# Attention rewritten in pipelined steps with a row maximum, x loaded beside the first projections

### What is the reference?

```python
xn = rms_norm(h, norm_w)
q, k, v, z_attn, z_ssd, xbc, dt_raw, gate_logits = split(xn @ w_in)
q, k = partial_rope(q, positions), partial_rope(k, positions)   # first 32 of 128 dims
for g, (window, d) in enumerate(((128, 1), (512, 4), (2048, 16))):   # 8 heads in each group
    scores = where(valid, q_blk @ k_blk.T * 128 ** -0.5, -inf)       # blocks of 128 queries, stride d
    m = max(scores); p = exp(scores - m); den = sum(p)
    out[g], lse[g] = (p @ v_blk) / den, m + log(den)
attn = sum(softmax(lse, over g) * out)
y_attn = (attn * silu(z_attn)) @ w_attn_br
y_ssd = rms_norm(ssd(conv(xbc), dt_raw) * silu(z_ssd)) @ w_ssd_br
merged = gates[0] * y_attn + gates[1] * y_ssd
return rms_norm(h + merged @ w_out)
```

### What does the change do?

The blocks of x are loaded into four buffers, the own half first, and the eight za projections (now token by token, kept in DRAM) stand between the transposes; the root of each row's mean square is taken on POOL by a power, and the scaling moves from DVE to ACT. The time steps dt come before attention. Attention is twelve steps (a pair of heads and a group). In each, the projections of this step alternate with the blocks of the step before, and a block is spread over three turns: scores, transpose of P, P times V. Queries are on the partitions: DVE adds the mask and takes the row maximum, ACT takes the exponential with its row sum, PE transposes P, ACT copies it, and each group's unscaled output goes to DRAM with its maximum and sum. Another 32 merges (MERGES) load the three groups' outputs, weigh and add them. The last blocks and merges run in the history slots. For the rope, a DMA swaps the two halves of 16 rows, and DVE does two products and a sum; the matmuls that summed are gone. The keys of history of group 0 are 128 columns in place of 512. Q, K and V have two buffers each. At the end, the last norm's root is also a power on POOL.

```diff
+def step_slots(st):
+
+    hb, g = STEPS[st]
+    q = [("q", st, 0), ("q", st, 1)]
+    k = [("k", st, 0, "own"), ("k", st, 1, "own")]
+    if g == 2:
+        k = [("k", st, 0, "hist"), ("k", st, 0, "own"), ("k", st, 1, "hist"), ("k", st, 1, "own")]
+    else:
+        k = [("k", st, 2, "hist")] + k
+    nb = {2: 16, 1: 12, 0: 9}[g]
+    return q + k + [("v", st, b0, min(4, nb - b0)) for b0 in range(0, nb, 4)]
...
+def start_sequence():
+
+    seq = [("xt", i) for i in range(4)]
+    for n in range(4):
+        seq += [("slot", ("za", n, 0)), ("xt", 4 + n)]
+    for n in range(4):
+        seq += [("slot", ("za", n, 1)), ("xt", 8 + 2 * n), ("xt", 9 + 2 * n)]
+    return seq + [("tables",), ("dt",)]
+
+
+def merge_entries(k):
+
+    out = []
+    if 0 <= k - 2 < 32:
+        out.append(("merge2",) + MERGES[k - 2])
+    if 0 <= k - 1 < 32:
+        out.append(("merge1",) + MERGES[k - 1])
+    if k < 32:
+        out.append(("merge0",) + MERGES[k])
     return out
 
...
+def attn_sequence():
+
+    seq, mk, rope = [], 0, None
+    for st in range(12):
+        slots = step_slots(st)
+        n = len(slots)
+        done_blocks = 0
+        for i, s in enumerate(slots):
+            seq.append(("slot", s))
+            if rope:
+                seq.append(("rope", rope))
+            rope = s if s[0] in "qk" else None
+            if st == 0 and i == 2:
+                seq.append(("dt to token major",))
+            if st:
+                upto = (2, 3, 4, 6, 7, 8, 9, 10)[i] if st == 11 else -(-8 * (i + 1) // n)
+                while done_blocks < upto:
+                    seq.append(("blk", 8 * (st - 1) + done_blocks))
+                    done_blocks += 1
+            if st > 3 or (st == 3 and i >= n):
+                hb, g = STEPS[st]
+                if g != 2 and i % 2 == 1 and mk < 8 * hb:
+                    seq += merge_entries(mk)
+                    mk += 1
...
+def hist_sequence(mk):
+
+    seq = []
     for k, s in enumerate(HS):
         seq.append(("slot", s))
         if s[2] == 0:
             seq.append(("halo", s[1]))
-        if k == 2:
-            seq.append(("dt to token major",))
         if k >= 2:
             seq.append(("tr", HS[k - 2]))
+        if k < 8:
+            seq.append(("blk", 90 + k))
+        elif k >= 9 and mk < 34:
+            seq += merge_entries(mk)
+            mk += 1
         if k >= 3 and HS[k - 3][2] == 4:
...
+    def x_load(i):
+        if i >= 4:
+            SP.wait_ge(*ev.at("x scaled", i - 4))
+        tb = XORDER[i]
+        SP.dma_start(out=m.xin[i % 4], in_=m.x[tb * 128:(tb + 1) * 128, :]).then_inc(*ev.sig("x_landed%d" % (i % 4), "xin", i, by=16))
...
+                SP.wait_ge(*ev.at("xT", 15))
+            if n >= 2:
+                SP.wait_ge(*ev.at("roped", ROPES[n - 2]))
+            for i, ct in enumerate(cts(s)):
+                v = qk_view(m, s, ct)
+                r_, m_ = v.shape[1], v.shape[2]
+                for a, b in ((0, 16), (16, 0)):
+                    SP.dma_start(out=m.swp[n % 2][a:a + 16, i * 512:i * 512 + r_ * m_].rearrange("p (r m) -> p r m", r=r_), in_=v[b:b + 16, :, :],
+                                 ).then_inc(*ev.sig("swapped%d" % (n % 2), "swap", s, by=16))
+        elif e[0] == "blk":
+            if e[1] >= 2:
+                o_store(e[1] - 2)
...
+    def x_transpose(i):
+        pb = 4 + 2 * (i % 2)
         psb = bank(pb, 2).bitcast(BF16)
-        PE.wait_ge(*ev.at("x scaled", tb))
-        wait_bank(pb)
...
-    def rope(k, tiles):
-        PE.wait_ge(*ev.at("roped sin", k))
-        wait_bank(*[4 + j for j in range(len(tiles))])
-        for j in range(len(tiles)):
-            PE.matmul(out=bank(4 + j)[0:32, :], lhsT=m.I32m, rhs=m.qcs[0:32, 0, j * 512:(j + 1) * 512], start=True, stop=False)
-            ins = PE.matmul(out=bank(4 + j)[0:32, :], lhsT=m.R32, rhs=m.qcs[0:32, 1, j * 512:(j + 1) * 512], start=False, stop=True)
-            free[4 + j] = ("rope stored", k)
-        ins.then_inc(*ev.sig("rope_summed", "rope", k))
...
-                PE.wait_ge(*ev.at("rope stored", [x for x in QKS if x[2:4] == (hb, g)][-1]))
-            nq, si = 128 - q0, nb % 2
-            sbk, obk = bank(4 + si), bank(6 + si)
-            wait_bank(4 + si)
-            for pc in range(npc):
-                for hh in range(2):
...
-                    PE.matmul(out=sbk[:, col:col + nq], lhsT=m.ident, rhs=m.masks[:, pc * 128 + q0:(pc + 1) * 128],
-                              start=(pc == 0 and hh == 0), stop=False, skip_group_check=True)
-            for pc in range(npc):
-                kb_ = blk - pc
-                for hh in range(2):
-                    col = (pc * 2 + hh) * nq
...
-                    idx += 1
-            for pc in range(npc):
-                ins = PE.matmul(out=obk[:, 256:256 + w2], lhsT=m.ones_b[:, :], rhs=pt[:, pc * w2:(pc + 1) * w2], start=False, stop=(pc == npc - 1),
-                                skip_group_check=True)
-            ins.then_inc(*ev.sig("attended", "pv", nb))
-            free[6 + si] = ("acc", nb)
...
+    def scores(n):
+        st, hb, g, r, j = block_of(n)
+        p = st % 2
+        wait_bank(5)
+        PE.wait_ge(*ev.at("roped", LASTK[st]))
...
+            else:
+                q0, k0 = (r * 256 + j * 128, r * 384 + j * 128) if g == 1 else (j * 128, j * 128)
+                ins = PE.matmul(out=bank(5)[:, h * 256:h * 256 + 256], lhsT=m.Qp[p][:, h, q0:q0 + 128], rhs=m.Kp[p][:, h, k0:k0 + 256], start=True, stop=True)
+        ins.then_inc(*ev.sig("scored", "S mm", n))
+        free[5] = ("sneg", n)
...
+    def p_transpose(n):
+        nk = 1 if block_of(n)[2] == 2 else 2
+        PE.wait_ge(*ev.at("P", n))
+        wait_bank(6)
+        pst = bank(6).bitcast(BF16)
+        for h in range(2):
+            for c in range(nk):
+                o = (h * 2 + c) * 128
+                ins = PE.transpose(out=pst[:, o:o + 128], in_=m.P[n % 2][:, h, c * 128:(c + 1) * 128], identity=m.ident)
+        ins.then_inc(*ev.sig("p_transposed", "PT mm", n))
...
+    def attend(n):
+        st, hb, g, r, j = block_of(n)
+        p = st % 2
+        PE.wait_ge(*ev.at("PT", n))
+        PE.wait_ge(*ev.at("evict", LASTV[st]))
...
+                                    start=True, stop=True, tile_position=(0, 64 * r2))
+            else:
+                v0 = r * 3 + j if g == 1 else j
+                for c in range(2):
+                    ins = PE.matmul(out=bank(7)[:, hs], lhsT=m.PT[n % 2][:, h, c, :], rhs=m.Vt[p][:, v0 + c, hs], start=(c == 0), stop=(c == 1))
...
+        elif e[0] == "blk":
+            n = e[1]
+            if 0 <= n - 2:
+                attend(n - 2)
+            if 0 <= n - 1 < 96:
+                p_transpose(n - 1)
+            if n < 96:
+                scores(n)
...
+    def exps(n):
+        w = 128 if block_of(n)[2] == 2 else 256
+        A.wait_ge(*ev.at("nm", n))
+        if n >= 2:
+            A.wait_ge(*ev.at("PT mm", n - 2))
+        ost = m.Ost[n % 4]
+        for h in range(2):
+            ins = A.activation(out=m.P[n % 2][:, h, 0:w], in_=m.sneg[:, h, 0:w], func=AF.Exp, scale=SCALE, bias=ost[:, h, 128:129], accum_out=ost[:, h, 129:130])
+        ins.then_inc(*ev.sig("exp_done", "P", n))
...
+    def pt_keep(n):
...
+        if n >= 2:
+            A.wait_ge(*ev.at("PV", n - 2))
+        A.activation(out=m.PT[n % 2][:, :, 0:nk, :], in_=bank(6).bitcast(BF16)[:, 0:512].rearrange("p (h c q) -> p h c q", h=2, c=2)[:, :, 0:nk, :], func=AF.Copy,
+                     ).then_inc(*ev.sig("pt_kept", "PT", n))
+
+    def o_keep(n):
+        A.wait_ge(*ev.at("PV", n))
+        A.activation(out=m.Ost[n % 4][:, :, 0:128], in_=bank(7)[:, 0:256].rearrange("p (h d) -> p h d", h=2), func=AF.Copy).then_inc(*ev.sig("o_kept", "O kept", n))
 
     def square(q):
...
-    V.memset(m.ones_b[:, :], 1.0)
     V.memset(m.ones_f[:, :], 1.0)
     nwT = cst[:, C_NWT:C_NWT + KC]
-    for tb in range(NB):
-        ssc, rs = m.stat[:, tb:tb + 1], m.stat[:, 16 + tb:17 + tb]
-        V.wait_ge(*ev.at("x squared", tb))
-        V.tensor_scalar(out=rs, in0=ssc, scalar1=1.0 / D, scalar2=EPS, op0=ALU.mult, op1=ALU.add).then_inc(*ev.sig("x_mean", "x mean", tb))
-        V.wait_ge(*ev.at("x root", tb))
-        V.reciprocal(out=rs, in_=rs).then_inc(*ev.sig("x_rs", "x rs", tb))
-        V.wait_ge(*ev.at("x rs", tb))
-        V.tensor_scalar(out=m.xsb[tb % 2], in0=m.xin[tb % 2], scalar1=rs, scalar2=None, op0=ALU.mult).then_inc(*ev.sig("x_scaled", "x scaled", tb))
-        V.wait_ge(*ev.at("xT", tb))
-        V.tensor_tensor(out=m.xnT[:, :, tb * 128:(tb + 1) * 128], in0=bank(4 + 2 * (tb % 2), 2).bitcast(BF16).rearrange("p (k t) -> p k t", k=KC),
...
-                V.wait_ge(*ev.at("rope", QKS[k - 1]))
-            V.tensor_tensor(out=m.qcs[0:32, 0, 0:nn], in0=pfs[0:32, :], in1=m.Ctab[0:32, lo:hi], op=ALU.mult)
...
-            if g == 2:
-                V.tensor_copy(out=dst, in_=src).then_inc(*ev.sig("accumulated", "acc", nb))
...
+    def rope(s):
...
```

(134 more changed lines are left out.)

819 lines of the change are left out of this document (452 added, 367 removed).

### Where does the old version spend its time?

The page is one execution under the profiler, slowest core; times in us unless marked ns, Lnnn a source line. Parts: engine busy times, 40 slices in busy tenths (PEclk is TensorE's granted clock), DMA queues, the critical chain, the costliest instruction groups (busy, mean ns, idle before and its releaser), DMA issues.

```text
span 3100.5 us, 41048 instructions; the slowest of 8 cores (3083.9 to 3100.5 us)
## 1 busy us (share of the span) xinstructions
PE 2654.3 (86%) x14988; PEld 1396.4 (45%) x14988; DVE 1387.0 (45%) x1342; ACT 959.6 (31%) x1563; POOL 836.3 (27%) x742
## 2 busy tenths in 40 slices
PE   1387889888888978879999989999899898589988
PEld 1254556545554455534444444444444444234433
DVE  4622232223222422266665677676676765520013
ACT  2222122212222221233333555455555545110001
POOL 0000000000000000000000376677676776634410
PEclk9998889888899888899999999999999999899999
DMA  7311222123122221234444456557466666988644
GB/s 189 102 31 28 41 38 52 28 36 53 28 41 41 37 39 18 41 74 81 82 82 87 83 116 140 126 116 157 116 133 139 121 138 153 234 197 174 142 133 136
DMA packets 102978, 294.88 MB, mean 95 GB/s; under 512 B 10208, under 2 KB 44000, under 8 KB 82656
## 3 DMA queue, kind: packets, MB, share of 16 engines
q0 software_dynamic: 25616, 155.46, 29.4%
q1 hardware_dynamic: 77168, 136.80, 15.4%
HBM read 413.60 MB, written 34.08 MB: 144 GB/s over the span
## 4 chain that ended last, share of the span: by engine, by line
PE 62%; DVE 14%; issue 8%; ACT 8%; DMA 6%; POOL 1%; SPq 1%; DVEq 0%; ACTq 0%; POOLq 0%
PE ps L605 37%; PE ps L672 8%; DVE arena L1214 7%; PE ps L874 4%; PE ps L860 3%; DMA arena<-Gd 3%; PE ps L707 2%; DMA arena<-x 1%; PE ps L635 1%; PE ps L689 1%; PE ps L711 1%; PE ps L695 1%; ACT arena L1048 1%; PE ps L636 1%; ACT arena L944 1%
## 5 line engine op out<-in xcount | busy, mean ns | idle before, releaser
L605 PE MATMUL ps<-xnT,wbf 128*128 128x512 bf16 x7680 | 1750.2, 388 | 61.2 <-ACT arena L910 17.3
L605 PEld LDWEIGHTS ps<-xnT,wbf 128*128 128x128 bf16 x7680 | 755.8, 100 | 1000.5 <-issue 166.4
L1340 POOL DMA_DIRECT2D wbf<-wt x145 | 82.8, 571 | 1436.0 <-PE ps L605 1090.9
L1214 DVE SCALAR_TENSOR_TENSOR arena<-arena,half 128x1024 f32<-128x1024 f32 x144 | 283.7, 1970 | 90.5 <-ACT arena L1003 80.1
L1138 DVE TENSOR_TENSOR arena<-ps,arena 32x1024 bf16<-32x1024 f32 (+1 forms) x72 | 78.7, 1094 | 424.8 <-ACT arena L921 424.8
L672 PE MATMUL ps<-wbf,xnT 128*128 128x256 bf16 x2368 | 263.2, 273 | 0.0
L672 PEld LDWEIGHTS ps<-wbf,xnT 128*128 128x128 bf16 x2368 | 250.7, 123 | 16.5 <-issue 10.2
L901 ACT ACTIVATE arena<-ps 32x1024 bf16<-32x1024 f32 (+1 forms) x72 | 66.1, 918 | 425.9 <-PE ps L636 425.9
L1278 DVE TENSOR_TENSOR arena<-arena 128x1024 bf16<-128x1024 f32 x64 | 113.2, 1769 | 153.9 <-ACT arena L1048 153.9
L1153 DVE TENSOR_TENSOR arena<-arena,ps 128x512 f32<-128x512 f32 x64 | 56.6, 885 | 265.3 <-PE ps L711 265.3
L1397 POOL TENSOR_TENSOR arena<-arena 128x512 f32<-128x512 f32 x64 | 98.7, 1542 | 253.4 <-DVE arena L1303 253.4
(11 more groups left out here) (157 smaller groups left out, 2767.8 us busy)
## 6 DMA issues: line engine op xcount, KB each, us to landing
wbf<-wt POOLq DMA_DIRECT2D x136, 1024.0 KB, 9.9
arena<-csd SPq DMA_DIRECT2D x64, 512.0 KB, 6.5
arena<-x SPq DMA_DIRECT2D x16, 1024.0 KB, 6.3
arena<-ecd SPq DMA_DIRECT2D x128, 128.0 KB, 6.7
Gd<-arena SPq DMA_DIRECT2D x32, 256.0 KB, 2.5
arena<-Gd SPq DMA_DIRECT2D x32, 256.0 KB, 8.7
U1d<-arena SPq DMA_DIRECT2D x16, 512.0 KB, 10.5
arena<-U1d SPq DMA_DIRECT2D x16, 512.0 KB, 6.4
```

Of the source, the lines that this page charges most:

```text
L605: ins = PE.matmul(out=bank(b0 + tt), lhsT=wb[:, kc, ct * 128:(ct + 1) * 128], rhs=rhs(koff + kc, tt), start=(first and kc == 0), stop=(las ...
L1214: V.scalar_tensor_tensor(out=m.cacc[k], in0=m.xraw[k][:, t:t + 1024], scalar=w[:, t:t + 1], in1=m.cacc[k], op0=ALU.mult, op1=ALU.add).then ...
```

### How long did it take before?

| | us |
|---|---|
| three timed runs | 3093.69, 3117.95, 3420.65; median 3117.95 |
| the profiled execution, its own time | 3101.57 |
| its span on the slowest core | 3100.5 (cores 3083.9 to 3100.5) |
| PE busy | 2654.3 (86%) |
| DVE busy | 1387.0 (45%) |
| ACT busy | 959.6 (31%) |
| POOL busy | 836.3 (27%) |

### What did the forecast say?

PE was taken to bound the kernel up to the history slots; 3101 less 210 (matmuls), 107 (waits), 50 (start) and 30 (clock), plus 25 (spill), gave 2729, stated as 2740 us, range 2650 to 2860.

### Did it help?

Faster: a run takes 5.4% less time than it did.

The changed kernel takes 2937.97 us (median of 4 runs, 2935.25 to 2939.86). Its ratio to the kernel before is 0.9459, 95% interval 0.9395 to 0.9523. The prediction was 2740 us, 2650 to 2860: the direction was right, and the gain is less than half of the one forecast. Comparisons here leave out executions in which the cores of a die were disturbed by a lower clock, so some medians are those of two or three runs.

A forecast was written before the change was run, and what follows sets the result against it.

The forecast's parts named there:

- the removed matmuls carry the gain: PE in attention: the masks, the ones and the rope's matmuls, 210.5 us of records, go away.
- the term of 210 us: PE in attention: removed matmuls, wider scores and shorter history keys less 384 transposes, 231 us of records, about 210 after overlap.
- the pipeline takes away most waits: PE's 157 us of waits for exponential, rope and v copy: three turns and two buffers remove 107, leaving 50 for new ones.
- 347 for matmuls, waits and clock together: Attention's forecast gain in us: 210 of matmuls, 107 of waits and 30 of clock.
- the 107 I gave: PE's waits in attention: 157 us, less 50 kept for new ones, gives 107 us gained.
- The reasons I named: Attention: the swap by DMA and DVE's in-order work cause new waits of PE, for which 50 us were kept.
- za and dt go beneath the wait for x: At the start: za and dt matmuls fill PE's 98.2 us wait for scaled x, gaining about 50; the rest is DMA.
- the spill into the history slots: History slots: blocks and merges that run there, with exp beside silu on ACT, cost about 25 us.
- The clock at 30 us: A PE with fewer gaps may be granted a clock above 0.86, counted at 30 us only.
- the forecast sum: Whole kernel: 3101 - 210 - 107 - 50 - 30 + 25 = 2729 us, stated as 2740.

### Why was the prediction right in direction and wrong in size?

The main cause of the measured gain of 164 us (3100.5 to 2936.5 us of span, ratio 0.946) is that the 96 blocks of attention no longer run in phases of their own but one by one between the projections, in three turns. Before, PE spent 2.86 us on a block of 256 keys, with waits for the exponential and at the lower level of its clock; now it spends 0.66 us where it does not wait, and the chain through DVE and ACT runs beneath 7 us of projection matmuls. With the blocks bunched again after one projection, and everything else of the change kept, the kernel took 3138 us: 200 us more, and 1.4% more than before the change. Attention was then 195 us longer than in the changed kernel and only 34 us shorter than before. So of the 229 us that attention gained, all but 34 came with the interleaving; the start and the history slots gave 65 us back. The 34 are a balance: removed matmuls and shorter history keys on one side, a longer chain for each block (mask and maximum on DVE, transpose and copy of P) on the other; neither side was run alone in the kernel before.

**That the removed matmuls carry the gain.** This is the step that failed most. I put 210 us on PE's matmuls in attention, nearly all of it from 210.5 us of records of the masks, the ones and the rope's sums, with a tenth taken off the whole for overlap. Both the size and the role were wrong. With 736 of these 832 matmuls put back into the changed kernel, PE was busy for 87 us more in attention (for 688 of them), and the kernel took 2979 us, 41 more; 43 us fell into waits for the exponential that PE had anyway. Records added up too high because the overlap is not spread evenly. Before the change a group of four short matmuls has a record of 0.63 us and the next group starts 0.43 us later; a matmul of the rope has 0.37 us and the next starts after 0.22. By such spacings the 832 took about 124 us of PE before (an estimate: 64 blocks at 2 x 0.43, 64 small ones at 0.21, 256 of the rope at 0.22). The Trainium skill, "Perfetto Trace Analysis", section "Tensor Engine Instruction (MATMUL, LD_WEIGHTS)", says that the end of a matmul in the profile is an estimate from its size, not an observation. The trace agrees: PE's records reach 0.2 us into the next group (0.63 against 0.43). The clock lowers the price further: the same groups follow after 0.22 us in the changed kernel. With 22 us for the shorter history keys and 18 us for the 336 new transposes in attention (0.055 each), the term of 210 us comes to about 128 by these spacings.

**That the pipeline takes away most waits.** Half right. Attention shortened by 229 us where I had 347 for matmuls, waits and clock together. Without the waits left over from the start (14.1 us for the rope's tables and 8.9 us for the time steps), idle time of PE in it fell by 64 us, from 157 to 93, not by the 107 I gave: PE still waits 89 us for the exponential. The reasons I named, the swap and DVE's order, are real. With the swap left out the kernel took 2904 us (34 less). With the merges' loads issued earlier and the merges one turn later about 31 us more came off on top of two other edits (by subtraction; not run alone). What I had not seen is how two latencies add up in one in-order engine: DVE idled 108 us for the swaps and 39 us for the loads of stored outputs, both ahead of the mask and maximum that the next exponential needs.

**That za and dt go beneath the wait for x, worth 50 us.** Wrong, the start lost 24 us. I said that what is left there is DMA, from a row of the first 77 us. Up to 58 us that held. From 58 us to the first q the DMA engines were busy for 0.34 of the time, and ACT did not wait for x. ACT has the scaling of the next block of x behind the tanh of the za slot, which waits for the za matmuls, so each turn is a serial chain: 7.7 to 9.1 us of matmuls, then 5.3 to 5.7 us of PE's idle time through tanh, square and scale, then the transpose at the lower clock. With only ACT's order changed the start shortened by 38 us and the kernel took 2907 us, 31 less; 36 us of PE's idle time stayed in the start, where DVE has a like order and x is late in part (ACT stood 5.2 us for a block). The scaling takes 1.99 us on ACT, where DVE took 1.29; what leaving it on DVE would give was not run. The step that failed is the reading of one wait (for x) as that of the new kernel: the diff showed ACT's order.

**That the spill into the history slots costs 25 us.** It cost 41 us, by another cause. I named exp beside silu. The merges' transposes shared one PSUM bank with those of the history blocks, and waited 38 us for DVE to empty it. With a bank of their own the kernel took 2911 us, 27 less.

**The clock at 30 us.** The direction held, 0.87 to 0.95 in attention, and the bunched run lost it again, 0.84 with 53 us more PE time for the same matmuls. The projections gained almost nothing by it (681.9/2946 = 0.231 us for 512 columns before, 708.3/3088 = 0.229 after). Its part lies in the blocks' short matmuls, which ran 0.43 us apart in groups of four before and 0.22 after. For the groups that stayed, scores and P times V, that is about 33 us (an estimate: two groups in each of 64 blocks at 0.21, and 0.1 in each of the 64 small ones), close to my 30. With the 128 above it makes 161 of the 165 us by which PE's busy time in attention fell, so the miss there lies in the price of the matmuls and not in the clock. The Trainium skill, "TensorE: Matmul & The Clock Gate", section "The HAM clock gate (the "warmup" mystery)", has it that the throttled state is the default and that activity releases it. In attention these traces agree: 0.84 with 258 of 1091 us idle, 0.95 with 116 of 896. In the first 77 us the row does not show it, 0.98 with PE busy for 20 us, though the transposes there ran at the lower level (1.87 us for 16).

So of the 208 us between the forecast sum and the measured one, 74 lie in the start, 118 in attention (75 in matmuls and clock, nearly all of it the price of the matmuls, and 43 in waits) and 16 in the history slots. With the start's order, the bank and the loads mended together, the kernel took 2844 and 2854 us. That is inside the range I had given, but by three edits that I had not foreseen, and still 104 us or more above my figure of 2740.

### What carries over to other kernels?

Short work with a long chain through other engines belongs between long matmuls, one turn apart, and its price on PE is the spacing of its groups there (0.22 us here), not the sum of its records (0.63 before the change). When work is said to go beneath another, write down each in-order engine's sequence for one turn: an evictor that waits for the new matmuls holds back everything behind it that those matmuls were to hide. And look at what an in-order engine waits for (small DMAs, a shared PSUM bank) ahead of the one operation that the bounding engine needs.

### What did the runs show of the hardware?

The rope's products on DVE differ in time between the dilations, which differ in the stride at which they read their f32 table. These are three of one line in the changed kernel, for dilation 1 (the table read in a row), 4 (16 bytes apart) and 16 (64 bytes apart), all of 32 rows by 1024:

```profile
426.46 1.21 DVE L1368 TENSOR_TENSOR arena<-arena 32x1024 f32<-32x1024 bf16 x1
```

```profile
531.26 2.00 DVE L1368 TENSOR_TENSOR arena<-arena 32x1024 f32<-32x1024 bf16 x1
```

```profile
481.44 1.89 DVE L1368 TENSOR_TENSOR arena<-arena 32x1024 f32<-32x1024 bf16 x1
```

The Trainium skill's "SBUF — State Buffer", section "Door 1: The DMA port swizzle", says that each access that crosses to a new line of 16 bytes pays a penalty. That fits these rows, a stride of 16 bytes included (2.00 against 1.21 us). Over the 72 ropes the first products took 107.6 us, where 72 of the short kind would be at most 87. The stride was not changed in a run, so it is argued and not shown. The swaps themselves, most of 32 KB, landed after 2.7 us (median of the 112 of that size), yet DVE waited up to 7.2 us for one.
